# Page keys and values in gathers of their own, q and z of mixer A scaled at their eviction, mixer B's first operands split inside mixer A

## What was changed

The rows of the page cache come from two tensors, keys and values, each gathered into two buffers of its own. Keys of step s+2 are asked for in slot 0 of step s, values of step s+1 in slot 1 of step s; the page steps begin two slots later. In mixer A the own tokens enter the q and z units unscaled; VectorE multiplies q and z by the tokens' rms factor as it takes them out of PSUM. The operand buffers and the weight stream are kept for both mixers: the own tokens are loaded again as a ninth block of mixer A, scaled and split there, and the q weights of mixer B are split during the two v units of the last block. Mixer B starts with its first q unit, and its attention steps, of which two stood ahead of it, all lie after units.

```diff
+W_GROUPS = (0, 3, 1, 2, 4, 7, 5, 6)
+WR = 3
     def cols_of(i):
-        return NO if i == 0 else (BLK + DEC_S if i == 1 else BLK)
+        return NO if i in (0, NB_A + 1) else (BLK + DEC_S if i == 1 else BLK)
     def by_dve(u):
-        return UNITS[u][0] in "vs"
+        return UNITS[u][0] in "qzvs"
     def ahead(u, at):
-        return i + 1 if i < NB and in_block(u) == at + LATER.get(i, 0) else 0
+        return i + 1 if in_block(u) == at + LATER.get(i, 0) else 0
-    PAGE_FROM = NEW_AT + 3
+    PAGE_FROM = NEW_AT + 5
-        kv = m_.sb("kv", [P, 2, NC, 2 * W])
+        page_k = m_.sb("page_k", [P, 2, NC, W])
+        page_v = m_.sb("page_v", [P, 2, NC, W])
...
@@ mixer A, SyncE @@
                 if q == 0:
-                    sp.dma_start(packed[:, :], t["a_consts"]).then_inc(consts, 16)
+                    sp.dma_start(g_attn[:, :], t["g_attn"]).then_inc(gains, 16)
...
+                if i == NB - 1:
+                    for c in range(NW // 2, NW // 2 + WR):
+                        load_w(c)
...
@@ mixer A, GpSimd @@
-            def gather(s):
-                if s >= 2:
-                    pool.wait_ge(av_done, s - 1)
-                for c in range(NC):
-                    at = PAGES - 1 - NC * s - c
-                    pool.indirect_dma_start(kv[:, s % 2, c, :], None, t["cache_kv"],
-                                            bass.IndirectOffsetOnAxis(ap=rows[:, at:at + 1], axis=0)).then_inc(kv_loaded[s % 2], 16)
+            def gather_keys(s):
+                if s >= 2:
+                    pool.wait_ge(scored, s - 1)
+                for c in range(NC):
+                    pool.indirect_dma_start(page_k[:, s % 2, c, :], None, t["cache_k"], row_of(s, c)).then_inc(k_loaded[s % 2], 16)
+
+            def gather_values(s):
+                if s >= 2:
+                    pool.wait_ge(av_done, s - 1)
+                for c in range(NC):
+                    pool.indirect_dma_start(page_v[:, s % 2, c, :], None, t["cache_v"], row_of(s, c)).then_inc(v_loaded[s % 2], 16)
...
-            pool.wait_ge(w_split, 2 * KC)
-            for s in range(2):
-                gather(s)
+            pool.wait_ge(w_split, 3 * KC)
+            gather_keys(0)
+            gather_values(0)
+            pool.wait_ge(w_split, 4 * KC)
+            gather_keys(1)
+            gather_values(1)
...
+                if r == 0 and 2 <= s + 2 < NP:
+                    gather_keys(s + 2)
                 if r == 1 and 2 <= s + 1 < NP:
-                    gather(s + 1)
+                    gather_values(s + 1)
...
@@ mixer A, VectorE @@
-            def first_scale(q):
-                dve.wait_ge(rms_done, 1)
-                nc.vector.tensor_tensor(x[:, k, :], x[:, k, :], rms[:, 0:NO]..., ALU.mult).then_inc(h_done, 1)
...
+                if i == NB + 1:
+                    dve.wait_ge(x_loaded, 16 * i)
+                    nc.vector.tensor_tensor(x[:, :, :], x[:, :, :], rms[:, 0:NO].unsqueeze(1).to_broadcast([P, KC, NO]),
+                                            ALU.mult).then_inc(h_done, 1)
+                    return
...
+                if kind == "q":
+                    dve.wait_ge(rms_done, 1)
+                    nc.vector.scalar_tensor_tensor(out=qT[:, m, :], in0=G[:, u % RING, 0:NO], scalar=1.0 / 8, in1=rms[:, 0:NO],
+                                                   op0=ALU.mult, op1=ALU.mult).then_inc(taken_dve, 1)
+                    return
+                if kind == "z":
+                    nc.vector.tensor_tensor(zT[:, m, :], G[:, u % RING, 0:NO], rms[:, 0:NO], ALU.mult).then_inc(taken_dve, 1)
+                    return
...
+            for q in range(PARTS):
+                first_low(q)
+                low_w(q)
+            for c in range(PARTS, KC):
+                low_w(c)
             for q in range(HALVES):
                 first_sum(q)
-            for c in range(PARTS):
-                low_w(c)
-            for q in range(PARTS + 1):
-                if q < PARTS:
-                    first_scale(q)
-                if q > 0:
-                    first_low(q - 1)
-            for c in range(PARTS, 2 * KC):
+            for c in range(KC, 2 * KC):
                 low_w(c)
...
+                if i == NB and UNITS[u][0] == "v":
+                    for c in range(NW + 4 * UNITS[u][2], NW + 4 * UNITS[u][2] + 4):
+                        low_w(c)
...
@@ mixer A, TensorE @@
-                pe.wait_ge(kv_loaded[s % 2], 16 * NC * (s // 2 + 1))
+                pe.wait_ge(k_loaded[s % 2], 16 * NC * (s // 2 + 1))
...
+                pe.wait_ge(v_loaded[s % 2], 16 * NC * (s // 2 + 1))
...
-            first_ms()
             for u in range(NU):
                 unit(u)
+                if u == 0:
+                    first_ms()
...
@@ mixer B @@
-    EARLY = 2
     LONG = [u for u in range(NU) if kind_of(u)[0] != "t"]
-    places = [-1] * EARLY + LONG[0:NSB + 2 - EARLY]
+    places = sorted(LONG + [u for u in TURN if u > LONG[NSB // 2 - 1]][0:2])[0:NSB + 2]
...
-            sp.dma_start(x[:, part(0, HALVES), :], t["x_own"][:, part(0, HALVES), :]).then_inc(first_loaded[0], 16)
+            load_kv(0)
             sp.dma_start(packed, t["b_consts"]).then_inc(consts, 16)
-            load_w(0)
-            load_kv(0)
-            sp.dma_start(x[:, part(1, HALVES), :], t["x_own"][:, part(1, HALVES), :]).then_inc(first_loaded[1], 16)
-            load_w(1)
+            load_w(W0 // 2 + KC // 2 + 2)
...
-            for q in range(PARTS):
-                first_scale(q)
-            for q in range(PARTS):
-                first_low(q)
-                low_w(q)
-            for n in steps_after(-1):
-                step_begin(n)
-                step_end(n)
-                low_w(PARTS + n)
-            for c in range(PARTS + EARLY, 2 * KC):
-                low_w(c)
```

More of the change, by code:

```diff
@@ L47 @@
 NB_B = KTILES * P // BLK
+W_GROUPS = (0, 3, 1, 2, 4, 7, 5, 6)
+WR = 3
 OQ = 16
 C = H * DEC_S
-A_CONSTS = {"g_attn": KC, "ident": P, "own_head4": W, "pick4": DEC_S, "newer": P, "every": P, "lane": 1, "bias": 1, "spread": P,
+A_CONSTS = {"ident": P, "own_head4": W, "pick4": DEC_S, "newer": P, "every": P, "lane": 1, "bias": 1, "spread": P,
             "fresh": DEC_S}
-B_CONSTS = {"ident": P, "g_attn": KC, "odd": 1, "own_bias": H, "later": GQ, "upto": P, "from_strip": 4 * P}
+B_CONSTS = {"ident": P, "odd": 1, "own_bias": H, "later": GQ, "upto": P, "from_strip": 4 * P}
 DIL_CONSTS = {"ident": P, "own_head": P, "pick_own": PAIRS * OQ, "win_count": 2 * 512 + DEC_S}
@@ L187, in project_a @@
         m_ = Mem(nc, ctx, "projA")
[L188 to L194, removed]
+        w_hi, w_lo, w_in, hi, lo, x, eps, g_attn = (kept[n] for n in ("w_hi", "w_lo", "w_in", "hi", "lo", "x", "eps", "g_attn"))
+        w_loaded, w_hi_done, w_split = kept["w_loaded"], kept["w_hi_done"], kept["w_split"]
         packed = m_.sb("packed", [P, sum(A_CONSTS.values())])
         part_of = parts_of(packed, A_CONSTS)
-        g_attn, ident, own_s, pick_s, newer, every, lane, bias = (part_of[n] for n in (
-            "g_attn", "ident", "own_head4", "pick4", "newer", "every", "lane", "bias"))
+        ident, own_s, pick_s, newer, every, lane, bias = (part_of[n] for n in (
+            "ident", "own_head4", "pick4", "newer", "every", "lane", "bias"))
         spread, fresh = part_of["spread"][0:C, :], part_of["fresh"][0:C, :]
@@ L232, in project_a @@
         set_up = m_.sem("set_up")
-        w_loaded = m_.sems("w_loaded", WR)
-        w_hi_done = m_.sem("w_hi_done")
-        w_split = m_.sem("w_split")
+        gains = m_.sem("gains")
         x_loaded = m_.sem("x_loaded")
@@ L256, in project_a @@
         rows_step = m_.sem("rows_step")
-        kv_loaded = m_.sems("kv_loaded", 2)
+        k_loaded = m_.sems("k_loaded", 2)
+        v_loaded = m_.sems("v_loaded", 2)
         n_scored = m_.sem("n_scored")
@@ L339, in _ @@
                     sp.dma_start(t["k_sb_own"][:, :, g * GQ:(g + 1) * GQ], own_T[:, :, g * GQ:(g + 1) * GQ]).then_inc(k_own_stored, 16)
+                if i == NB:
+                    load_w(NW // 2 + WR)
                 for u in range(PER):
                     store_values(i, u)
+            for c in range(NW // 2 + WR + 1, NW // 2 + WR + 3):
+                load_w(c)
             sp.wait_ge(new_stored, 32)
@@ L349, in _, with row_of @@
             nc.gpsimd.memset(qs[:, :, :], 0.0).then_inc(set_up, 1)
-            def gather(s):
+            def row_of(s, c):
+                at = PAGES - 1 - NC * s - c
+                return bass.IndirectOffsetOnAxis(ap=rows[:, at:at + 1], axis=0)
+            def gather_keys(s):
[4 more added lines that the diff above has]
+            def gather_values(s):
                 if s >= 2:
@@ L381, in low_w @@
                 g, k = c // KC, c % KC
-                dve.wait_ge(consts, 16)
+                dve.wait_ge(gains, 16)
                 dve.wait_ge(w_hi_done, c + 1)
@@ L458, in fan_out_decoded @@
                 dve.wait_ge(set_up, 3)
-                dve.wait_ge(taken_act, PAIRS)
```

(113 more changed lines are left out.)

66 lines of the change are left out of this document (18 added, 48 removed).

## The computation

```python
def _rmsnorm(x, g):
    out = xf * lax.rsqrt(jnp.mean(xf * xf, axis=-1, keepdims=True) + EPS)
    return out * g

def _project(x, attn_norm, w_in):
    h = _rmsnorm(x, attn_norm)
    proj = jnp.einsum('bsd,de->bse', h, w_in)
    q_sb, k_sb, v_sb, z_sb, q_dl, k_dl, v_dl, z_dl = jnp.split(proj, 8, axis=-1)

def _stick_breaking(q, k, v, q_pos, k_pos, bias):
    z = jnp.einsum('bqhd,bkhd->bhqk', q, k) / math.sqrt(HEAD_DIM) + bias
    log_1m = jnp.where(mask, jax.nn.log_sigmoid(-z), 0.0)
    rest = lax.cumsum(log_1m, axis=3, reverse=True) - log_1m
    a = jnp.where(mask, jnp.exp(jax.nn.log_sigmoid(z) + rest), 0.0)
    return jnp.einsum('bhqk,bkhd->bqhd', a, v)

# new tokens: the past comes through the page table
k_past = cache_k_sb[i][page_table].reshape(dec_b, past, N_HEADS_SB, HEAD_DIM)
v_past = cache_v_sb[i][page_table].reshape(dec_b, past, N_HEADS_SB, HEAD_DIM)
```

## The kernel as it stood

| | us |
|---|---|
| time, median of 3 runs | 932.76 (932.27 to 932.84) |
| profiled execution, its own time | 931.12 |
| profiled execution, span of its slowest core | 929.3 |
| spans of the 8 cores | 913.8 to 929.3 |
| TensorE (PE) busy | 736.4 (79%) |
| VectorE (DVE) busy | 458.2 (49%) |
| ScalarE (ACT) busy | 302.1 (33%) |
| GpSimd (POOL) busy | 187.6 (20%) |
| DMA | 130.65 MB, mean 141 GB/s |

### Profiler output for the unedited kernel

The page is one execution under the profiler, slowest core; times in us unless marked ns, Lnnn a source line. Parts: engine busy times, 40 slices in busy tenths (PEclk is TensorE's granted clock), DMA queues, the critical chain, the costliest instruction groups (busy, mean ns, idle before and its releaser), DMA issues. The chain is left out here.

```text
span 929.3 us, 13492 instructions; the slowest of 8 cores (913.8 to 929.3 us)
## 1 busy us (share of the span) xinstructions
PE 736.4 (79%) x5510; PEld 577.5 (62%) x5510; DVE 458.2 (49%) x708; ACT 302.1 (33%) x535; POOL 187.6 (20%) x182
## 2 busy tenths in 40 slices
PE   2879966876668866956788698999999983985977
PEld 1866745664556645845475465788777761554977
DVE  4655724131313323106465458835648514996863
ACT  4452302120211212004343433433334321444563
POOL 0200221232122313000210310403404113750000
PEclk9889978887877988986798799999999996998889
DMA  6882154445443653036526315174331117922731
GB/s 183 229 291 83 54 183 160 159 138 172 178 147 114 218 156 114 35 122 206 159 80 148 113 39 153 65 229 124 118 119 40 41 51 250 336 103 98 240 130 47
DMA packets 55333, 130.65 MB, mean 141 GB/s; under 512 B 7132, under 2 KB 25820, under 8 KB 54120
## 3 DMA queue, kind: packets, MB, share of 16 engines
q1 hardware_dynamic: 46056, 96.23, 32.8%
q0 software_dynamic: 9216, 33.56, 11.0%
HBM read 111.90 MB, written 26.25 MB: 149 GB/s over the span
## 5 line engine op out<-in xcount | busy, mean ns | idle before, releaser
L356 POOL DMA_INDIRECT projA_kv<-in_cache_kv,projA_rows x64 | 71.2, 1112 | 230.4 <-PE projA_OS L840 179.7
L784 PE MATMUL projA_G<-projA_hi,projA_w_hi 128*128 128x256 f32 (+1 forms) x320 | 101.5, 317 | 15.0 <-DVE projA_lo L424 5.4
L784 PE MATMUL projA_G<-projA_hi,projA_w_lo 128*128 128x256 f32 (+1 forms) x320 | 97.2, 304 | 0.5 <-issue 0.5
L1557 PE MATMUL projB_G<-projB_w_hi,projB_hi 128*128 128x512 f32 (+1 forms) x232 | 96.8, 417 | 0.0
L784 PE MATMUL projA_G<-projA_lo,projA_w_hi 128*128 128x256 f32 (+1 forms) x320 | 96.6, 302 | 0.0
L1557 PE MATMUL projB_G<-projB_w_lo,projB_hi 128*128 128x512 f32 (+1 forms) x232 | 93.8, 404 | 0.0
L1557 PE MATMUL projB_G<-projB_w_hi,projB_lo 128*128 128x512 f32 (+1 forms) x232 | 93.7, 404 | 0.0
L784 PEld LDWEIGHTS projA_G<-projA_hi,projA_w_hi 128*128 128x128 f32 x320 | 68.1, 213 | 26.1 <-issue 9.3
L809 PE MATMUL projA_Z<-projA_kv,projA_qs 128*32 128x128 f32 x512 | 26.3, 369 | 62.5 <-DMA projA_kv<-in_cache_kv,projA_rows 62.5
L1221 POOL TENSOR_TENSOR projB_kn<-projB_kn,projB_g_qk 128x512 f32<-128x512 f32 (+1 forms) x16 | 22.1, 1381 | 253.0 <-DVE projB_kn L1296 253.0
L784 PEld LDWEIGHTS projA_G<-projA_hi,projA_w_lo 128*128 128x128 f32 x320 | 68.4, 214 | 1.0 <-issue 0.9
(11 more groups left out here) (252 smaller groups left out, 1631.1 us busy)
## 6 DMA issues: line engine op xcount, KB each, us to landing
projA_w_in<-in_w_in SPq DMA_DIRECT2D x16, 512.0 KB, 8.7
projB_w_in<-in_w_in SPq DMA_DIRECT2D x16, 512.0 KB, 4.5
projA_x<-in_x_keys_a SPq DMA_DIRECT2D x7, 1024.0 KB, 7.5
projB_x<-in_x_keys_b SPq DMA_DIRECT2D x6, 1024.0 KB, 10.1
scratch_kA<-kst SPq DMA_DIRECT2D x16, 256.0 KB, 2.9
scratch_vA<-v_out SPq DMA_DIRECT2D x16, 256.0 KB, 2.4
projB_kA<-scratch_kA SPq DMA_DIRECT2D x16, 256.0 KB, 3.5
projB_vA<-scratch_vA SPq DMA_DIRECT2D x16, 256.0 KB, 4.3
```

Of the source, the lines that this page charges most:

```text
L356: pool.indirect_dma_start(kv[:, s % 2, c, :], None, t["cache_kv"], bass.IndirectOffsetOnAxis(ap=rows[:, at:at + 1], axis=0)).then_inc(kv_l ...
L784: mm = nc.tensor.matmul(out, lhs, rhs, start=(k == 0 and p == 0), stop=(k == KC - 1 and p == 2))
L1557: mm = nc.tensor.matmul(out, lhs, rhs, start=(k == 0 and p == 0), stop=(k == KC - 1 and p == 2))
```

## Expected

The prediction took TensorE to bound mixer A, stopped by gathers into the shared buffer. It summed 63 + 14 + 1 = 78 us off 932.76, about 855 us, and predicted 856 us, range 838 to 880.

## Measured

Faster: a run takes 10.2% less time than it did.

| | before | changed |
|---|---|---|
| time, median of 4 | 932.8 us | 845.49 us (835.51 to 870.11) |
| profiled execution | 931.12 us | 840.32 us |
| span of its slowest core | 929.3 us (core 7) | 838.5 us (core 5) |
| spans of cores 0 to 3 | 920.4 to 927.2, core 1 913.8 | 794.3 to 809.1 us |
| spans of cores 4 to 7 | 918.7 to 929.3 us | 825.0 to 838.5 us |

The change is faster: ratio 0.8983, 95% interval 0.8939 to 0.9028. The ratio leaves out two executions in which two cores of one die (cores 0 to 3 are one die, 4 to 7 the other) ran at a lower clock; it stands for 837.9 us (932.8 times 0.8983), 95 us less. The forecast was 856 us and 78 us less, and its range began at 838.

A forecast was written before the change was run, and what follows sets the result against it.

The forecast's parts named there:

- The gather waits would go: Mixer A's page steps: some 60 of the 62.5 us TensorE waits for gathers, in fourteen stops, would go.
- Each stop also costs clock: Mixer A: about 3 us at half clock after each of fourteen stops, some 20 us, taken as 15 us less.
- The chain behind each score: Mixer A's softplus, scan and exp: with faster slots its 12.1 us wait should about double, 12 us back.
- Mixer A 63 us less: Mixer A as a whole: gather waits and clock gained, less the chain's longer wait, make 63 us less.
- The handoff between the mixers: From mixer B's first load to its first q product: 14 us less of 20.8 us, q starting near 411 us.
- The start: Kernel start: first product near 13 instead of 20.12 us, but sums of squares and weight arrival leave 1 us less.
- The strongest rival: Page gathers: twice as many instructions with half-size rows pace steps at over 20 us, about 942 us; unlikely, slower 0.03.

## Afterwards

### Why the prediction was right in its direction and too small in its size

The main cause of the gain is that keys and values no longer share a page buffer. With the shared one a gather could start only two slots ahead of the score that needed it, and TensorE stopped 62.5 us for it. With that part of the change alone the kernel took 876 to 883 us instead of 932.8, with the rest alone 902 to 909. The gain came out at 95 us where 78 were forecast, mainly because mixer B's side gave 34 us and not 14.

**The gather waits would go: right.** The prediction took 60 of 62.5 us; all of it is gone. The trace has no such row after, on either die.

**Each stop also costs clock, 15 us: the mechanism right, the size too small where no core paused.** Before, a stretch behind a stop ran at 0.50, that is 1.2 of 2.4 GHz, after TensorE had worked 0.48 us in the 6 us ahead. From the first to the last v unit's copy the granted clock of core 0 rose from 0.88 to 0.99. TensorE was busy 218.2 us with the same matmuls instead of 243.2, so 25.0 us less. With the 61.7 us of waits that is nearly all of the 89.4 us that mixer A lost there. On core 7, with its pauses, the clock rose to 0.94 only, and the busy time fell by 10.4 us. The Trainium skill, "TensorE: Matmul & The Clock Gate", section "HAM oscillation — how this bites in real kernels", describes the same pattern of a load wait in each step that puts the next step at the low clock; the trace agrees with its 0.50 behind a stop.

**The chain behind each score would wait twice as long, 12 us back: wrong.** The chain is softplus, scan and exp, and TensorE then waits to turn the weights that come out of it. The forecast doubled this wait. It went from 12.1 us to 14.0 on core 5 and 15.2 on core 7, and from 12.0 to 9.6 on core 0.

**Mixer A 63 us less: 55.5 to 57.6 on the cores that end last, for a reason that was not foreseen.** On cores 5 and 7 mixer A lost 57.6 and 55.5 us where core 0 lost 89.4, because TensorE paused, without a semaphore to wait for, in the stages with gathers. Core 7's 55.5 us are 62.5 of waits and 10.4 of busy time, less 12.6 of pauses, 3.1 of the chain, 1.4 of a later first copy and 0.3 of smaller gaps. With the gathers of fourteen of the sixteen steps left out those cores ended mixer A 26 us earlier (321.2 for 347.4 us). With plain loads of the same size and rate both dies ended it at 315 us and the kernel took 812.92 us. So the pauses belong to the indirect gathers and not to the rate of bytes; whether to their form, to their page addresses or to GpSimd's share stays open. What TensorE lacks in a pause is open too. The Trainium skill, "Runtime: NRT & Kernel Launch", section "Instruction fetch mechanics", says that each engine refills its instructions in 16 KiB blocks over a DMA queue of its own, mostly hidden. The trace agrees: it has such a queue with 44 packets and 0.72 MB, so 16 KB each. A late refill is not what stopped TensorE in the pause looked at: from 162 to 174 us core 7 moved no packet on a queue of instructions.

**The handoff between the mixers, 14 us: this is the step that failed.** It measured 34 us on core 7. The sum took 20.8 us from B's first load to its first product as idle, and then subtracted 4 for two moved attention steps and 2 or 3 for a later end of mixer A. From A's last copy to B's first product 23.9 us became 4.2, so 19.7 us. And the stretch from B's first to its last product, which was taken as unchanged but for the two steps added to it, became 14.4 us shorter. The waits of TensorE inside it had no term in the sum. Core 7, before and then after:

```profile
PE projB_Z L1581 <- ACT projB_E L1488: 17.3, 4, 5.9
PE projB_Z L1599 <- DVE projB_s_lo L1346: 8.0, 7, 2.8
```

```profile
PE projB_Z L1550 <- ACT projB_E L1469: 5.5, 3, 2.7
PE projB_Z L1568 <- DVE projB_s_lo L1342: 4.6, 8, 1.2
...
PE projB_Z L1550 <- DVE projB_upto_r L1320: 1.1, 1, 1.1
```

The waits for the exp (the first row) and for the low part of the softplus (the second) were 25.3 us and became 10.1, with 1.1 in a third row. Two parts of the change touch them. The weight ring of B went from two buffers to three: with the loads two deep again this stretch grew by 9 to 11 us, and ScalarE's wait for weights from 11.3 to 26.0 us, where it had been 26.8 before (core 5). ScalarE ran its work in the order of the program, so a score that was ready stood behind a weight that was not. Core 0, before:

```profile
510.62 0.92 PE L1590 MATMUL projB_Z<-qT,projB_kA 64*128 64x192 f32 x8
515.76 1.34 ACT L1412 ACTIVATE projB_w_hi<-projB_w_in,projB_g_attn 128x512 fp32r<-128x512 f32 x2 [9.60 <-DMA projB_w_in<-in_w_in]
519.00 0.79 ACT L1477 ACTIVATE projB_E<-projB_Z 128x768 f32<-128x768 f32 x1
...
522.09 0.57 PE L1581 MATMUL projB_Z<-projB_b_mix,projB_strip_r 128*128 128x384 f32 x2 [2.44 <-ACT projB_E L1488]
```

The scores were there at 511.5 us. ScalarE stood idle for the weight until 515.8 us and took them up at 519.0, and TensorE then waited for the exp behind them. The second part is that the attention steps stand behind later units: with the early ones back at the first unit the stretch grew by 4.9 us on the cores that can be compared.

**The start, 1 us less: missed by little.** The first product came at 13.1 instead of 20.1 us on core 7, but the first v unit's copy at 90.5 instead of 89.1, so 1.4 us later.

**The strongest rival, about 942 us, did not happen.** In it twice as many gather instructions of 1.1 us, with rows of half the size, would have paced the steps. GpSimd went from 20% to 30% busy. And rows of half the size did not double the packets: 9,216 became 10,240 for the same 33.56 MB, 144 for each gather before and 80 after.

Together, on core 7: 55.5 + 19.7 + 14.4 + 3.4 = 93 us, against 63 + 14 + 1 = 78; the 3.4 us lie behind B's last product. Mixer B's side gave 20 us more than forecast, mixer A 8 less.

### What to carry to other kernels

When two operands are loaded together but freed at different times, the later one sets when the next load may start; split the load and each gets its own lead. When a change deepens a ring of buffers that an engine working in order feeds from, look at every wait for that engine, even for work that the change does not name. And when a load moves from a time of idling to a time of work, compare the cores: what it disturbs shows only then.

### What the runs showed of the hardware

- Indirect gathers made TensorE pause on one die's four cores and not on the other's; mixer A ended 20 to 26 us later there than with the gathers left out. On one chip it was cores 4 to 7, on another cores 0 to 3 (last v copy 365.3 us on core 3, 314.9 on core 7). With one gather of keys and values together, for which TensorE waited 69.7 us, mixer A had no such pauses.
- Nearly half of what the pauses cost was clock: of the 33.5 us between core 7 and core 0, 15.0 were busy time of the same matmuls at 0.94 instead of 0.99.
- The die that pauses differs in the kernel before as well: from issue to landing its profile gives 5.7 to 6.0 us for an indirect gather on cores 0 to 3 and no time on cores 4 to 7. On the other chip the times are missing on cores 0 to 3, and there those cores pause. No run shows how the two hang together.
- Plain loads of the same size, from the same engine at the same places, at 216 GB/s in all, made no pause; GpSimd spent 0.54 us on each where an indirect gather took 1.03 to 1.08.
- Gathers of 2 KB rows instead of 4 KB rows moved the same bytes in 11% more packets, not in twice as many.
